# Two transposed low parts made earlier, fifteen expert pairs sent, and the final adding by tile with identity products

### Which function is being tuned?

```python
h = rmsnorm(x, norm_mix_gain)
q, k, v, gate, u, vs = split(h @ w_in)
ret = silu(gate) * groupnorm(retention(q, k, v))      # per head of 128
sgu = gelu(u) * (causal(w_s) @ rmsnorm(gelu(vs)) + b_s)
x = x + concat(ret, sgu) @ w_out
t = rmsnorm(x, norm_ffn_gain)
for e in range(32):                                   # gates are 0 but for two experts a token
    act = silu(t @ w_gate_up[e]) * (t @ w_up[e]) * gates[:, e]
    y += act @ w_down[e]
out = rmsnorm(x + y, final_norm_gain)
```

### What was edited?

The low parts of the gating half of tiles 0 and 1 are made between the third and the fourth tile of the retention normalisation. Only the last pair is summed by products; fifteen are sent. The last pair's gate and up weights come in two halves of the contraction with a semaphore each. Its token sums go tile by tile, and for tiles 2 and 3 the two returned rows are added to them in PSUM by products with the identity. VectorE and ScalarE finish tile by tile. The branch for crowded experts gets a finish of its own.

```diff
-EARLY_SUMS = 6
+BACK = 2
-SUMMED = NGROUP - 1
+SUMMED = 1
 SENT = NPAIR - SUMMED
@@ which pairs are summed
         def by_sums(r, q):
-            if isinstance(r, int):
-                return r == NGROUP - 1 and q == LAST - 1
-            return q == 0
+            return isinstance(r, int) and GP * r + q >= SENT
@@ SyncE
-            group(NGROUP - 1, LAST - GP)
+            sp.wait_ge(s_gu, NPAIR - GP)
+            for half in range(2):
+                for i in range(2):
+                    for m, w in ((0, w_gate), (1, w_up)):
+                        sp.dma_start(wgu[i][:, m, half_rows(half)], w[NE - 2 + i][:, half_rows(half)]
+                                     ).then_inc(s_wlast[half], 16)
+            sp.wait_ge(s_down, 2 * (NPAIR - GP))
+            for i in range(2):
+                down(i, NE - 2 + i, s_wd[0])
@@ ScalarE, the end
-            for t in range(NT):
-                act.wait_ge(s_added, SUMS * (SUMMED - 1) + t + 1)
-                half_squares(t, 0, 1)
-            act.activation(root_again[:], eps, ACT.Sqrt)
-            for t in range(NT):
-                act.wait_ge(s_added, SUMS * (SUMMED - 1) + NT + t + 1)
-                half_squares(t, 1, 1)
-                ...
-                deviation(2, slice(t, t + 1), half_ss[:, 4, t:t + 1], half_ss[:, 5, t:t + 1])
+            act.activation(root_again[:], eps, ACT.Sqrt)
+            for t in range(NT):
+                if t < BACK:
+                    act.wait_ge(s_back, TOPK * t + TOPK)
+                else:
+                    act.wait_ge(s_added, SUMS * (SUMMED - 1) + 2 * t + 2)
+                sum_squares(t, 2, xs[0][:])
+                act.wait_ge(s_ss, NT + t + 1)
+                deviation(2, slice(t, t + 1), stat[:, 6, t:t + 1], eps)
@@ VectorE, retention normalisation
                         ins.then_inc(s_on, 1)
+                        if n == 2:
+                            for t in range(2):
+                                transposed_low("mT", mT_hi, mT_lo, t, 1)
                 if g == 51:
-                    for t in range(NT):
+                    for t in range(2, NT):
                         transposed_low("mT", mT_hi, mT_lo, t, 1)
@@ VectorE, the end
-            def add_back(pick):
-                for t in range(NT):
-                    dve.wait_ge(s_yin[t], 16 * TOPK)
+            def add_back(t):
+                dve.wait_ge(s_yin[t], 16 * TOPK)
+                dve.wait_ge(s_added, 2 * t + 2)
+                for pick in range(TOPK):
                     if pick:
-                        dve.wait_ge(s_back, NT * (pick - 1) + t + 1)
+                        dve.wait_ge(s_back, TOPK * t + pick)
                     dve.tensor_tensor(x[:, t, :], y_in[:, pick, t, :], x[:, t, :], ALU.add
                                       ).then_inc(s_back, 1)
...
+            def add_last(t):
+                for c in range(2):
+                    dve.wait_ge(s_sum, SUMS * (SUMMED - 1) + 2 * t + c + 1)
+                    add(2 * t + c, s_added, last_sum_bank, True)
+            def finished(t):
+                rstd(2, slice(t, t + 1), 1 + NT + t + 1).then_inc(s_rstd2, 1)
+                dve.wait_ge(s_rstd2, t + 1)
+                dve.scalar_tensor_tensor(outrow[:, t, :], x[:, t, :], rstd_of(2, t), gain_row[:],
+                                         ALU.mult, ALU.mult).then_inc(s_out, 1)
...
-            add_back(0)
-            add_back(1)
-            dve.wait_ge(s_back, TOPK * NT)
-            add_pair(NGROUP - 1, LAST - 1, banks=last_sum_bank)
+            add_last(0)
+            add_last(1)
+            add_back(0)
+            add_back(1)
+            finished(0)
+            add_last(2)
+            finished(1)
+            add_last(3)
+            finished(2)
+            finished(3)
@@ TensorE, token sums (and the last pair waits for s_wlast[0], s_wlast[1] ahead of its halves)
+                back = by_tile and t >= BACK
                 for y in (y_hi, y_lo):
-                    ins = pe.matmul(banks[i % len(banks)][:, :], spread_to[0:width, tokens(t)],
+                    ins = pe.matmul(dst, spread_to[0:width, tokens(t)],
                                     y[0:width, c * R:(c + 1) * R], start=(y is y_hi),
-                                    stop=(y is y_lo))
+                                    stop=(y is y_lo and not back))
+                if back:
+                    pe.wait_ge(s_yin[t], 16 * TOPK)
+                    for pick in range(TOPK):
+                        ins = pe.matmul(dst, ident, y_in[:, pick, t, c * R:(c + 1) * R],
+                                        start=False, stop=(pick == TOPK - 1))
                 ins.then_inc(sem, 1)
```

More of the change, by code:

```diff
@@ L436, in build @@
         g_prep = sem("general_preparation_steps")
+        g_ss = sem("general_squares_summed")
+        g_sd = sem("general_deviation_made")
+        g_rstd = sem("general_final_scale_made")
+        g_out = sem("general_rows_finished")
+        g_stored = sem("general_output_stored")
+        s_wlast = [sem(f"last_weights_loaded{half}") for half in range(2)]
         s_half = sem("first_gate_up_half_done")
@@ L536, in by_sums @@
         def by_sums(r, q):
-            if isinstance(r, int):
-                return r == NGROUP - 1 and q == LAST - 1
-            return q == 0
[L543 to L547, removed]
+            return isinstance(r, int) and GP * r + q >= SENT
         def sums_before(r, q):
-            if isinstance(r, int):
-                return 0, 0 if r == 0 else NGROUP - 2
-            return 1, -1 if q == 0 else 0
+            return max(GP * r + q - SENT, 0) if isinstance(r, int) else 0
         def sent_before(r, q):
-            if isinstance(r, int):
-                return 0, q if r == 0 else GP + 2 * (NGROUP - 2) + q
-            return 2, 1 + max(q - 1, 0)
+            return (0, min(GP * r + q, SENT)) if isinstance(r, int) else (GP, q)
         def after(eng, sem, r, per_pair, pairs, add=0):
             mul, const = pairs
-            if not isinstance(r, int) and per_pair * (mul + const) + add == 0:
-                return
             at_least(eng, sem, r, per_pair * mul, per_pair * const + add)
@@ L571, in wait_down_read @@
             after(eng, s_y, r, 2, sent_before(r, q))
-            after(eng, s_ylo, r, 2, sums_before(r, q))
+            if sums_before(r, q):
+                eng.wait_ge(s_ylo, 2 * sums_before(r, q))
         def comes(r, q):
@@ L732, in _ @@
                     sp.dma_start(y_in[:, pick, t, :], y_rows[row:row + P, :]).then_inc(s_yin[t], 16)
-            sp.wait_ge(s_down, 2 * NPAIR)
+            for t in range(NT):
+                sp.wait_ge(s_out, t + 1)
+                sp.dma_start(out[0, tokens(t), :], outrow[:, t, :]).then_inc(s_stored, 16)
+            sp.wait_ge(s_stored, 16 * NT)
             with if_crowded(sp):
@@ L741, in _ @@
                     down(0, e, g_w)
-            for t in range(NT):
-                sp.wait_ge(s_out, t + 1)
-                sp.dma_start(out[0, tokens(t), :], outrow[:, t, :]).then_inc(s_stored, 16)
-            sp.wait_ge(s_stored, 16 * NT)
+                for t in range(NT):
+                    sp.wait_ge(g_out, t + 1)
+                    sp.dma_start(out[0, tokens(t), :], outrow[:, t, :]).then_inc(g_stored, 16)
+                sp.wait_ge(g_stored, 16 * NT)
         @block.scalar
@@ L918, in group @@
                     after(act, s_sent, r, 16, sent_before(r, q))
-                    after(act, s_sum, r, SUMS, sums_before(r, q))
+                    if sums_before(r, q):
+                        act.wait_ge(s_sum, SUMS * sums_before(r, q))
                     if by_sums(r, q):
@@ L936, in _ @@
                 act.wait_ge(g_added, SUMS * NE * NWIN)
-            for t in range(NT):
-                act.wait_ge(s_added, SUMS * (SUMMED - 1) + t + 1)
-                half_squares(t, 0, 1)
-            act.activation(root_again[:], eps, ACT.Sqrt)
-            for t in range(NT):
-                act.wait_ge(s_added, SUMS * (SUMMED - 1) + NT + t + 1)
-                half_squares(t, 1, 1)
-                act.wait_ge(s_hbias, 2)
-                act.wait_ge(s_hss, 3 * NT + t + 1)
-                deviation(2, slice(t, t + 1), half_ss[:, 4, t:t + 1], half_ss[:, 5, t:t + 1])
+                for t in range(NT):
+                    if t:
+                        act.wait_ge(g_ss, t)
+                    act.activation(xs[0][:], x[:, t, :], ACT.Square, accum_out=stat[:, 6, t:t + 1]
+                                   ).then_inc(g_ss, 1)
+                act.wait_ge(g_ss, NT)
+                act.activation(stat[:, 7], stat[:, 6], ACT.Sqrt, scale=1.0 / D, bias=eps
+                               ).then_inc(g_sd, 1)
         @block.gpsimd
@@ L1442, in gated_low, with gate_pair, add @@
                                          ALU.mult, ALU.subtract).then_inc(sem, 1)
-            def gate_pair(r, q):
-                after(dve, s_sum, r, SUMS, sums_before(r, q))
+            def gate_pair(n):
+                if n:
```

(76 more changed lines are left out.)

### What does the profiler show before the change?

One profiled execution on the slowest core, in us unless ns is written; L12 is line 12 of the kernel. 1 busy time (PEld: TensorE's weight loads), 2 busy tenths in 40 slices (PEclk: granted clock), 3 DMA queues, 4 the chain that ended last, 5 costly groups with the idle time before them and its releaser, 6 DMA issues.

```text
span 512.7 us, 6580 instructions
## 1 busy us (share of the span) xinstructions
PE 449.1 (88%) x2272; PEld 282.0 (55%) x2272; DVE 237.8 (46%) x617; ACT 143.8 (28%) x244; POOL 81.7 (16%) x82
## 2 busy tenths in 40 slices
PE   4899999999999699996889999999999999787811
PEld 3688888888888588883343334333433433233310
DVE  3827837347845844127243346235435632011386
ACT  3655426253262531545011110111111110011115
POOL 1404435012500300011221100110110010100000
PEclk9999999999999899996989999999999999899966
DMA  8632498621222129945799999999999999996624
GB/s 311 187 104 82 129 362 265 192 81 63 69 76 82 41 103 404 394 196 216 276 379 409 418 418 417 417 420 419 420 420 419 419 419 421 416 419 284 245 88 164
DMA packets 33978, 141.80 MB, mean 277 GB/s; under 512 B 5873, under 2 KB 6145, under 8 KB 22176
## 3 DMA queue, kind: packets, MB, share of 16 engines
q1 hardware_dynamic: 28800, 132.13, 65.4%
q0 software_dynamic: 4720, 9.14, 5.2%
q10 hardware_dynamic: 432, 0.19, 0.2%
HBM read 134.04 MB, written 14.68 MB: 290 GB/s over the span
## 4 chain that ended last, share of the span: by engine, by line
PE 74%; DMA 10%; DVE 6%; SPq 5%; issue 2%; ACT 1%; DVEq 0%; POOLq 0%; ACTq 0%
PE ps_bank L1726 17%; PE ps_bank L1675 11%; PE ps_bank L1677 11%; PE ps_bank L1676 11%; PE ps_bank L1756 8%; DMA sb_wgu<-in_w_expert_up 5%; PE ps_bank L1739 3%; PE ps_bank L1559 3%; PE ps_bank L1719 3%; SPq L640 2%; DMA sb_y_in<-y_rows 2%; PE ps_bank L1570 2%; PE ps_bank L1641 2%; DVE sb_orow L1250 1%; SPq L637 1%
## 5 line engine op out<-in xcount | busy, mean ns | idle before, releaser
L1726 PE MATMUL ps_bank<-sb_wgu,sb_xsT 128*64 128x512 f32 x512 | 119.4, 604 | 9.8 <-DMA sb_wgu<-in_w_expert_up 8.9
L1726 PEld LDWEIGHTS ps_bank<-sb_wgu,sb_xsT 128*64 128x64 f32 x512 | 37.4, 138 | 74.1 <-issue 73.8
L1675 PE MATMUL ps_bank<-sb_w_hi,sb_hT_hi 128*128 128x512 f32 x176 | 71.6, 407 | 2.2 <-DVE sb_w_lo L1085 2.2
L1677 PE MATMUL ps_bank<-sb_w_hi,sb_hT_lo 128*128 128x512 f32 x176 | 69.5, 395 | 0.0
L1676 PE MATMUL ps_bank<-sb_w_lo,sb_hT_hi 128*128 128x512 f32 x176 | 69.4, 394 | 0.0
L1756 PE MATMUL ps_bank<-sb_wd,sb_actT 128*64 128x512 f32 x256 | 58.8, 599 | 9.0 <-DVE sb_actT L1430 5.1
L1085 DVE SCALAR_TENSOR_TENSOR sb_w_lo<-sb_w_raw,sb_gmix,sb_w_hi 128x512 fp32r<-128x512 f32 x44 | 38.2, 886 | 50.8 <-ACT sb_w_hi L783 50.7
L1424 DVE TENSOR_TENSOR sb_acts<-sb_silu_g,ps_bank 128x256 f32<-128x256 f32 x16 | 6.7, 421 | 113.8 <-ACT sb_silu_g L896 113.8
L783 ACT ACTIVATE sb_w_hi<-sb_w_raw,sb_gmix 128x512 fp32r<-128x512 f32 x44 | 31.4, 721 | 64.4 <-PE ps_bank L1677 38.5
L896 ACT ACTIVATE sb_silu_g<-ps_bank 128x256 f32<-128x256 f32 x16 | 6.2, 384 | 138.5 <-PE ps_bank L1726 138.5
L1020 POOL DMA_INDIRECT sb_xs<-hx_rows,sb_row_of x16 | 16.2, 1015 | 157.7 <-DVE sb_row_of L1360 139.3
(11 more groups left out here) (196 smaller groups left out, 585.2 us busy)
## 6 DMA issues: line engine op xcount, KB each, us to landing
sb_wd<-in_w_expert_down SPq DMA_DIRECT2D x32, 1024.0 KB, 21.6
sb_wgu<-in_w_expert_gate_up SPq DMA_DIRECT2D x30, 1024.0 KB, 18.0
sb_wgu<-in_w_expert_up SPq DMA_DIRECT2D x30, 1024.0 KB, 20.6
sb_w_raw<-in_w_in SPq DMA_DIRECT2D x44, 256.0 KB, 3.3
y_rows<-sb_wide SPq DMA_DIRECT2D x16, 256.0 KB, 4.1
sb_w_raw<-in_w_out SPq DMA_DIRECT2D x16, 256.0 KB, 2.8
sb_y_in<-y_rows SPq DMA_DIRECT2D x8, 512.0 KB, 7.5
sb_x<-in_x SPq DMA_DIRECT2D x4, 512.0 KB, 6.1
```

The lines of the kernel that those rows point to most:

```text
L1675: pe.matmul(dst, high[:, k, tokens(t)], w_hi_of(g), start=first, stop=False)
L1677: ins = pe.matmul(dst, low[:, k, tokens(t)], w_hi_of(g), start=False, stop=last)
L1726: ins = pe.matmul(gate_up_bank[half, :], xsT[:, k, half], wgu[slot][:, :, k, :], start=(k == 0), stop=(k == ND - 1))
```

### What were the times without the change?

| what | before |
|---|---|
| median of 3 runs | 515.45 us (515.06 to 516.61) |
| profiled execution: its time, its span | 514.5 us, 512.7 us |
| busy TensorE / VectorE / ScalarE / GpSimd | 88% / 46% / 28% / 16% |
| DMA rate from 300 to 460 us, from 470 to 480 us | 417 to 420 GB/s, 109 GB/s |
| chain that ended last | TensorE 74%, DMA 10%, VectorE 6%, SyncE's queue 5% |
| a pair's 16 gate and up products (32 records, 456.17 us on) | 7.09 us |
| returned rows read back, issued from 477.43 us | 8 transfers of 512 KB |
| granted clock 456 to 480 us, 492 to 513 us | 1.00, 0.58 |

### What was expected?

It took TensorE's idle time before the projection, DMA at about 420 GB/s in the expert stage, and VectorE's work at the end as limits. -2.5 + 1.7 - 8.3 = -9.1 us gave 506.4 us, range 502.5 to 510.5.

### Did it help?

Faster: a run takes 1.0% less time than it did.

The change made the kernel 1.05% faster: the ratio to the kernel before is 0.9895 (95% interval 0.9874 to 0.9916), by the ratio 5.4 us (4.3 to 6.5). The medians are 510.9 us against 516.97 us. The forecast was 9.1 us. The profiled execution took 510.62 us, with a span of 508.8 us.

The account below looks back on a forecast made before the run.

Parts of the forecast that it names:

- Low parts between the third and fourth tile: Before the projection of the gated rows: the first low part starts 2.9 us earlier, of which 2.5 us should last.
- the term of 1.7 us: Expert stage, bound by DMA: three more sent pairs add 0.73 MB, which costs 1.7 us.
- The removed sums: Expert stage, bound by DMA: the 3 x 16 token-sum products that leave TensorE give nothing there.
- The last pair's halves: Last pair: weights arriving in halves start its products some 2.7 us earlier, taking its sums out of the end's way.
- the four half-row adds of tiles 0 and 1: At the end: these VectorE adds come before the returned rows of the last tile land, at 491.6 us.
- The end: After the last returned rows land: finishing by tiles ends at 501.3 instead of 509.6 us, 8.3 us less.
- the identity products: At the end, tiles 2 and 3: eight of about 0.89 us, four after the last landing, done at 495.5 us.

### Why the gain was 5.4 us and not the 9.1 us forecast

The main cause of the measured outcome is the finish by tiles with identity products, which brings 8.3 us up to the last output row. The low parts made earlier bring 3.2 us more. Against them stand about 3.5 us for the three more sent pairs and 1.9 us between the last output row and the end. That is 6.1 us, against 5.4 us (4.3 to 6.5) by the times. The forecast had 1.7 us for the sent pairs and nothing for the way from the last row to the end; these two terms, 1.8 and 1.9 us too good, are what it missed.

**Low parts between the third and fourth tile: the right place, the amount partly by chance.** The forecast was that the first low part starts 2.9 us earlier and that 2.5 us of this last. The stretch from the first normalisation to the first pair's products went from 85.33 to 82.16 us, 3.2 us, and with only this part of the change in the kernel it went to 82.13 us and the kernel was 3.7 us faster (2.1 to 5.2). TensorE needed the bank that VectorE frees with the first low part; its wait for it fell from 4.2 to 2.0 us, 2.2 us and not 2.9, as VectorE now waits 0.85 us for ScalarE's high part. About 1 us more came from something the forecast did not count: in the 4 us behind the longer wait TensorE's granted clock was 0.57, and behind the shorter one it stayed at 1.00.

**Sent pairs: the term of 1.7 us was mis-sized.** It was priced as bytes over the full rate. With fifteen pairs sent and everything else as before, the kernel was 3.5 us slower (1.8 to 5.1). In the traces the fifteenth pair's weights landed 206.5 and 208.6 us after the first pair's products began with twelve sends, and 211.6, 211.3, 210.3 and 209.6 us with fifteen (the changed kernel, the sends alone, the changed kernel with idle products, and without identity products): means 207.5 and 210.7, 3.2 us. Of this 1.9 us are the 0.80 MB that the sends really moved (the forecast had 0.73). The 5.1 us between the one trace before and the one after overstate it: a trace in which only the low parts had moved was 2.2 us longer than before's there, with 1.0 MB more of later weights moved meanwhile. Whether a send costs more than its bytes is open: the rest, 1.3 us, is less than the 2.2 us by which the two traces with twelve sends differ, and the interval of the times reaches down to 1.8 us. With every send issued twice the weights landed 9.6 us later for some eleven more sends, 0.9 us each against 0.64 us by their bytes at 415 GB/s, but VectorE waited for sends in that kernel. How used rows lie on partitions matters (another order of places: stage 6.3 us longer, kernel about 7.6 us slower), but no run shows a loss by this for the order in use. The removed sums gave nothing back, as forecast: the DMA rate in the stage was 419 GB/s before and after.

**The last pair's halves: the step failed.** The forecast said that weights in halves start the last pair's products 2.7 us earlier and take its sums out of the way of the end. They started at 473.83 us, 2.1 us later than before (471.75), directly behind the fifteenth pair's down products. The halves removed TensorE's wait of 2.8 us for these weights, but the fifteenth pair's down products ran 5.1 us later: its weights landed 2.5 us later, and its gate and up products took 9.76 us in place of 7.09. VectorE began its finish at 487.98 us; the four half-row adds of tiles 0 and 1 were done at 490.84 us, still ahead of the last returned row at 492.78 us, so this part of the forecast came true. What the halves alone are worth no run shows.

The slow products did not hold back the sent rows. From the landing of the fifteenth pair's weights to the issue of the read-back it took 21.4 to 21.5 us whether that pair's products took 7.09, 8.78 or 9.76 us, since the last send landed only 0.2 to 0.7 us behind the last weights. With idle products ahead of the fifteenth pair its products took 7.09 us again, VectorE's finish began 1.5 us earlier after the issue of the read-back, and the last output row ended 0.8 us earlier. That the missing sums cause the slow products is not shown: after an idle time of 3.50 us in the kernel with the sends alone they took 7.09 us, after 3.52 us in the changed kernel 9.76, and after 2.83 us ahead of the last pair 7.09 us in the kernel before and 8.75 us with the sends alone.

By the Trainium skill, "TensorE: Matmul & The Clock Gate", part 1 on the clock gate, the gate's phase against a kernel's work differs between runs. The traces agree as far as one execution of each goes: in the changed kernel the fourteenth and fifteenth pairs' products took 7.09 and 9.76 us, and in the kernel without identity products, which is the same up to the last token sums, 8.65 and 8.78 us.

**The end: the amount was near up to the last output row, by another route, then 1.9 us were lost.** The forecast was 8.3 us. From the issue of the read-back to the end of the last output row the traces show 32.21 us before and 23.88 us after, 8.3 less; against the other two traces with the old end (31.44 and 31.80 us) it is 7.6 and 7.9. That it equals the forecast is partly luck. The forecast let the identity products end at 495.5 us (its own figures, four products of 0.89 us from 491.6 on, give 495.2) and put the rest behind them. In the trace they end at 498.83 us, 0.94 us each, and VectorE sets the time, with 15.9 us of nearly unbroken work from its last low part on. The read-back itself was 1.4 us shorter, 12.8 in place of 14.2 us from its issue to the last row. Without identity products the stretch was 4.2 us longer and the kernel 3.1 us slower than with them.

From the last output row to the end of the span it took 4.96 us instead of 3.06. The step that failed is the unspoken one that the tail behind the last row stays as it was. All five traces with the new end have 4.7 to 5.0 us there, all three with the old one 3.0 to 3.1. The output store's view before:

```profile
L744 SPq DMA_DIRECT2D out<-sb_outrow x4: 332/335/342, 505.5 to 509.7; - x4
...
DMA to landing us min/median/max: 2.6/2.7/2.7
```

and after:

```profile
L736 SPq DMA_DIRECT2D out<-sb_outrow x4: 332/335/338, 497.0 to 503.9; - x4
...
DMA to landing us min/median/max: 2.6/3.1/3.7
```

The last store, issued at 503.86 us, lands after 3.7 us in place of 2.6, at 507.58, and then 1.2 us pass to the end instead of 0.4. The 0.8 us are SyncE's branch for crowded experts, which the change put behind the wait for the stores. SyncE read its flag at 484.5 us before,

```profile
L581 SPq TENSOR_LOAD <-sb_crowded x1: 462/462/462, 484.5 to 484.5; - x1
```

and after only when the last store had landed:

```profile
L572 SPq TENSOR_LOAD <-sb_crowded x1: 469/469/469, 507.6 to 507.6; - x1
L572 SPq FUSED_REGOPS  x1: 183/183/183, 508.1 to 508.1; - x1
L572 SPq SEQ_ASSERT  x1: 18/18/18, 508.3 to 508.3; - x1
L572 SPq COMPARE_BRANCH  x1: 50/50/50, 508.4 to 508.4; - x1
```

The other 1.1 us are the slower store. The DMA view of the time from its issue to its landing, 503.86 to 507.58 us, shows a transfer on another queue beside it:

```profile
q14 instruction: 1, 0.01, 1.4%
```

In the five traces with the new end the second and the fourth store took 3.0 to 3.7 us, each with one such transfer; the first and the third took 2.6 us, without one or with one that began in their last 0.2 us. The twelve stores of the three traces with the old end took 2.6 to 2.7 us, without any. No run takes these transfers away, so that they slow the stores is not shown.

**The range.** The median of 510.9 us lies above 502.5 to 510.5 us. The range was counted from a median before of 515.45 us over three runs; over the ten runs beside the result it was 516.97 us. But the gain of 5.4 us (4.3 to 6.5) is short of 9.1 us whatever the starting point. The forecast leaned on a single trace of a stage bound by DMA, in which two traces with the same sends differ by 2.2 us.

### What carries over to other kernels?

In a stage bound by DMA, taking work off TensorE wins nothing, and each transfer added costs at least its bytes over the rate: here 0.64 us for 0.27 MB, and 0.9 to 1.2 us as measured. Cut traces at instructions that both kernels share before comparing them, since spans of single executions differ by up to 3.8 us ahead of any change, and cut a stage that waits for a transfer at its landing: work put in front of the next instruction moves time from one stage to another. At an end bound by VectorE, products with the identity that add rows in PSUM are a good trade, but look also at what stands between the last output row and the last instruction; a branch behind the wait for the last store cost 0.8 us here.

### What did the runs show of the hardware?

- The order of used rows over partitions changes the time of a stage in which indirect gathers and sends share the DMA engines with a full weight stream: the same 7.10 MB in the indirect queue, 211.7 to 218.0 us for the stage, and a rate of 402 instead of 414 GB/s from 250 to 460 us.
- In a stage that runs at 419 GB/s throughout, the same stage with the same twelve sends took 206.6 and 208.8 us; the difference is weights of later pairs that had moved before the awaited ones had landed (79.33 and 80.34 MB).
- Idle times of 3.50 and 3.52 us on TensorE ahead of the same products were followed by 7.09 us in one kernel and 9.76 us in another.
- The read-back of sent rows was issued 21.4 to 21.5 us after the fifteenth pair's weights had landed, with that pair's products at 7.09, 8.78 or 9.76 us: the last send landed 0.2 to 0.7 us behind the last weights of the stream.
- After 4.2 us idle TensorE ran its next 4 us at a granted clock of 0.57; after 2.0 us idle at the same place it stayed at 1.00.
- SyncE's branch on a flag that is read on the chip took 0.85 us (507.60 to 508.45 us) when it stood behind the last store.
